# First weights ahead of most row tiles, pooling rows and pooling weights at other times, in a streaming-encoder step

### What does this kernel compute?

```python
h = rmsnorm(x, g)
q, k, v, ga, u, gb, mg = split(h @ w_in)          # 8 blocks of 1024 columns
att = stick_breaking(q, k, v)                     # 8 heads x 128, strictly causal
#   A[t,s] = sigmoid(z_ts) * prod_{s<j<t} (1 - sigmoid(z_tj))
pb  = multi_scale_pool(u, buf, w_pool) * pool_scale   # 4 groups x 256, windows 2/4/8/16
#   buf: the 15 rows before (zeros for a prompt, state_pool for the sampled stream)
m = sigmoid(mg_a) * ((att * silu(ga)) @ w_br_a) + sigmoid(mg_b) * ((pb * silu(gb)) @ w_br_b)
y = rmsnorm(x + m @ w_out, final_g)
# also returned: k, v and the last 15 rows of u, of both kinds of stream
```

### What was edited?

- Eleven buffers in place of eight take the first rows. The reads of rows 4 to 15 wait until W0 holds head 0's weights (64 counts of its semaphore); rows 0 to 3 don't.
- In sequence 0 ScalarE copies the transposed rows from PSUM to hT; VectorE did so. For sequence 1 VectorE still does.
- The first pooling weights (W2) are issued behind the last projection of head 0, not after the 11th row; W1 is still issued after row 14. In sequence 0 the pooling halves start with head 1 and not with head 0, and head 6, which had none, has half 5.
- A next set of pooling weights is issued behind the GpSimd sums of the last chunk, not at its projection.
- The pooling rows spt are read behind row 3 at the start, into a place within GBT, and transposed before sequence 0's attention; before, they were read and transposed ahead of sequence 1's attention.

```diff
--- before.py
+++ after.py
@@ -18,11 +18,12 @@
 SCALE = 128.0 ** -0.5
 EPS = 1e-6
 MASKV = -240.0
-NXS = 8
+NXS = 11
 NXL = 3
 NO = 6
 GS = 8
-HALVES = {0: [0], 1: [1], 2: [2], 3: [3], 4: [4], 5: [5], 6: [], 7: [6, 7]}
+HALVES = [{0: [], 1: [0], 2: [1], 3: [2], 4: [3], 5: [4], 6: [5], 7: [6, 7]},
+          {0: [0], 1: [1], 2: [2], 3: [3], 4: [4], 5: [5], 6: [], 7: [6, 7]}]
 
 
 class Eng:
@@ -175,7 +176,6 @@
     part_d = offs["at"]
     kTc = [alloc("kTc%d" % i, [128, GS, 128], BF16) for i in range(NCU)]
     cst = [alloc("cst%d" % i, [128, GS, 128], BF16) for i in range(NCU)]
-    spt = nc.alloc_sbuf_tensor_at("spt", [16, D], F32, offset=(part_d + 31) // 32 * 32)
 
     offs["at"] = region
     wout = alloc("wout", [128, KC, D], BF16)
@@ -198,6 +198,7 @@
     fg_bc = alloc("fg_bc", [128, D], F32)
     ob = [alloc("o%d" % i, [128, D], F32) for i in range(NO)]
     assert offs["at"] <= region
+    spt = nc.alloc_sbuf_tensor_at("spt", [16, D], F32, offset=gb_at + 8192)
 
     psZ = [nc.alloc_psum_tensor("psZ%d" % i, [128, 1024], F32) for i in range(2)]
     psO = nc.alloc_psum_tensor("psO", [128, 512], F32)
@@ -297,12 +298,12 @@
     x_fill = [0] * (NXS + NXL)
     x_read = [(0, 0)] * (NXS + NXL)
 
-    def plan_xin(s, tt, mt):
+    def plan_xin(s, tt, mt, w0=0):
 
         b = tick("xfirst") % NXS if s == 0 else NXS + tick("xlate") % NXL
         x_fill[b] += 1
         xin_q.append(add("xin", s=s, tt=tt, n=b, rows=128 if tt < TT else DS,
-                         x=dict(fill=x_fill[b], mt=mt, sq=x_read[b][0], hn=x_read[b][1], pod=count.get("pout", 0))))
+                         x=dict(fill=x_fill[b], mt=mt, sq=x_read[b][0], hn=x_read[b][1], w0=w0, pod=count.get("pout", 0))))
 
     def plan_stats(s, tt):
 
@@ -430,9 +431,9 @@
             p = dict(g=g, tc=tc, wd=wd, t0=t0, uh=Uhist if tc < NQ else Uhist_s, fix=tc == 0, n=tick("pool"), s=s)
             end = half % 2 == 1 and tc == cs[-1][0]
             for j in range(2):
-                pieces = group("u", s, 0, u, tc, t0, wd, ("u", s, g, tc, j), last=end and j == 1, j=j, p=p)
-
-                def pool(p=p, j=j):
+                pieces = group("u", s, 0, u, tc, t0, wd, ("u", s, g, tc, j), j=j, p=p)
+
+                def pool(p=p, j=j, end=end):
                     x = dict(p, u=ready[("u", s, g, p["tc"], j)], lev=count.get("lev", 0), nfix=count.get("fix", 0),
                              zp_before=zp_of.get(p["n"] - 1), k=2 * p["n"] + j)
                     count["lev"] = x["lev"] + g + (1 if p["fix"] else 0)
@@ -440,6 +441,8 @@
                         count["fix"] = x["nfix"] + 1
                     p["x%d" % j] = x
                     add("pool", s=s, g=g, j=j, x=x)
+                    if end and j == 1:
+                        load_next(u.slot)
 
                 def pbf(p=p, j=j):
                     add("pbf", s=s, g=g, j=j, x=p["x%d" % j])
@@ -485,7 +488,7 @@
         x = dict(src=[ready[("ga", s, h, tc)] for tc in range(NQ + (1 if s == LAST else 0))])
         add("silu", s=s, h=h, wd=T + (DS if s == LAST else 0), x=x)
         silu_done[(s, h)] = tick("silu") + 1
-        for half in HALVES[h]:
+        for half in HALVES[min(s, 1)][h]:
             for f in gate_groups(s, half):
                 f()
 
@@ -578,7 +581,7 @@
 
         def head_extras(h):
             gr = proj_groups(s, h + 1) if h + 1 < NH else []
-            bg = [pool_groups(s, half) for half in HALVES[h]]
+            bg = [pool_groups(s, half) for half in HALVES[min(s, 1)][h]]
             flat = []
             for b in bg:
                 flat += b
@@ -802,34 +805,37 @@
             order = ([TT] if s == LAST else []) + list(range(TT))
             plan_xin(s, order[0], 0)
             add("gload", s=s, x=dict(mt=0))
-            for k in range(1, NXS - 1):
-                plan_xin(s, order[k], 0)
+            for k in range(1, NXS):
+                plan_xin(s, order[k], 0, 0 if k < 4 else 64)
+                if k == 3:
+                    add("sload")
             add("seq", s=s, x=dict(out=None))
             gi = 0
             plan_stats(s, order[0])
             for k in range(len(order)):
-                if k + NXS - 1 < len(order):
-                    plan_xin(s, order[k + NXS - 1], 0)
                 if k + 1 < len(order):
                     plan_stats(s, order[k + 1])
+                if k + NXS < len(order):
+                    plan_xin(s, order[k + NXS], 0)
                 plan_turn()
-                if k in (11, 14):
-                    load_next(2 if k == 11 else 1)
-                    plan[-1].x = dict(hn=k)
+                if k == 14:
+                    load_next(1)
+                    plan[-1].x = dict(hn=k, use=None)
                 while gi < len(prj) and gi < (k - 3) * len(prj) / 16:
                     run_pieces(prj[gi])
                     gi += 1
-            add("scales")
             while gi < len(prj):
                 run_pieces(prj[gi])
                 gi += 1
+            load_next(2)
+            plan[-1].x = dict(hn=count["norm"], use=PU[(s, 0)].last)
+            add("scales")
+            for half in range(2):
+                add("spool", half=half, use=pj_bank())
         else:
             add("seq", s=s, x=dict(out=last_out["u"]))
             for it in prj:
                 run_pieces(it)
-        if s == LAST:
-            for half in range(2):
-                add("spool", half=half, use=pj_bank(), x=dict(hn=count["norm"]))
         plan_attention(s)
         rest = plan_merge(s)
         plan_out(s, s + 1 if s + 1 < NSEQ else None, *rest)
@@ -1108,6 +1114,11 @@
                                  bias=EPS).then_inc(s_stat, 1)
                     w.wait_ge(s_stat, 3 * p.n + 2)
                     e.activation(out=rsT[0:r, p.j:p.j + 1], in_=rsT[0:r, p.j:p.j + 1], func=AF.Exp, scale=-0.5).then_inc(s_stat, 1)
+                elif p.kind == "norm_ev" and p.s == 0:
+                    u = p.use
+                    w.wait_ge(full[u.b], u.f)
+                    e.activation(out=hT[:, :, p.tt * 128:p.tt * 128 + p.rows], in_=pst3(u.b)[:, :, 0:p.rows],
+                                 func=AF.Copy).then_inc(free[u.b], 1)
                 elif p.kind == "nsq":
                     r = p.rows
                     if p.n > 1:
@@ -1202,7 +1213,7 @@
                     w.wait_ge(full[t.b], t.f)
                     e.scalar_tensor_tensor(out=hn[k][0:r, :], in0=xt[x["b"]][0:r, :], scalar=rsT[0:r, p.j:p.j + 1], in1=g_bc[0:r, :],
                                            op0=ALU.mult, op1=ALU.mult).then_inc(s_hn, 1)
-                elif p.kind == "norm_ev":
+                elif p.kind == "norm_ev" and p.s > 0:
                     w.wait_ge(full[u.b], u.f)
                     e.tensor_copy(out=hT[:, :, p.tt * 128:p.tt * 128 + p.rows], in_=pst3(u.b)[:, :, 0:p.rows]).then_inc(free[u.b], 1)
                 elif p.kind == "q_ev":
@@ -1330,6 +1341,8 @@
                         w.wait_ge(full[u.b], u.f)
                     if x is not None:
                         w.wait_ge(s_hn, x["hn"])
+                        if x["use"] is not None:
+                            w.wait_ge(full[x["use"].b], x["use"].f)
                     for j, (src, c0) in enumerate(p.u.src):
                         e.dma_start(out=W[p.u.slot][:, :, j, :], in_=src[:, :, c0:c0 + 128]).then_inc(s_w[p.u.slot], 16)
                 elif p.kind == "consts":
@@ -1427,14 +1440,14 @@
                 elif p.kind == "gload":
                     w.wait_ge(s_mt, x["mt"])
                     e.dma_start(out=g_bc[:], in_=norm_g.partition_broadcast(128)).then_inc(s_g, 16)
-                elif p.kind == "spool" and p.half == 0:
-                    w.wait_ge(s_hn, x["hn"])
+                elif p.kind == "sload":
                     e.dma_start(out=spt[0:POOLBUF, :], in_=spool).then_inc(s_spt, 16)
                 elif p.kind == "xin":
                     w.wait_ge(s_mt, x["mt"])
                     w.wait_ge(s_pod, 16 * x["pod"])
                     w.wait_ge(s_square, x["sq"])
                     w.wait_ge(s_hn, x["hn"])
+                    w.wait_ge(s_w[0], x["w0"])
                     src = xs[:, :] if p.tt == TT else xp[p.s, p.tt * 128:(p.tt + 1) * 128, :]
                     e.dma_start(out=xt[p.n][0:p.rows, :], in_=src).then_inc(s_x[p.n], 16)
                 elif p.kind == "kv_ev":
```

### Where does the old version spend its time?

The page is one execution under the profiler, slowest core; times in us unless marked ns, Lnnn a source line. Parts: engine busy times, 40 slices in busy tenths (PEclk is TensorE's granted clock), DMA queues, the critical chain, the costliest instruction groups (busy, mean ns, idle before and its releaser), DMA issues.

```text
span 2197.9 us, 36680 instructions; the slowest of 8 cores (2178.7 to 2197.9 us)
## 1 busy us (share of the span) xinstructions
PE 1943.9 (88%) x11784; PEld 1011.9 (46%) x11784; DVE 984.0 (45%) x1909; ACT 1161.8 (53%) x1537; POOL 605.7 (28%) x894
## 2 busy tenths in 40 slices
PE   2699999999897799999779989999998886899998
PEld 1454454454443244454445545545555442444443
DVE  3455554554542311356635545464545423321226
ACT  3166667776776533213246666676766756211124
POOL 1243233222202223321033434334233122223210
PEclk9899999999999999999989999999999999999999
DMA  7903413512515256559543654437366344234217
GB/s 164 123 25 44 62 30 44 67 31 40 68 35 63 19 114 115 90 116 227 181 50 52 71 60 61 57 50 84 51 72 76 57 64 39 23 39 39 20 68 259
DMA packets 327600, 162.01 MB, mean 74 GB/s; under 512 B 240572, under 2 KB 312252, under 8 KB 327416
## 3 DMA queue, kind: packets, MB, share of 16 engines
q0 software_dynamic: 238208, 63.45, 30.8%
q1 hardware_dynamic: 89208, 96.22, 14.4%
HBM read 171.77 MB, written 51.30 MB: 101 GB/s over the span
## 4 chain that ended last, share of the span: by engine, by line
PE 73%; ACT 7%; DMA 6%; issue 6%; DVE 4%; POOL 2%; SPq 1%; DVEq 0%; ACTq 0%; POOLq 0%
PE psP L918 11%; PE psZ L1070 10%; PE psP L1070 8%; PE psP L929 8%; PE psZ L997 6%; PE psP L958 5%; PE psO L1053 5%; PE psZ L1010 5%; PE psZ L1026 5%; ACT AT L1148 4%; PE psO L1070 3%; DMA W<-w_in 2%; DVE acc L1283 2%; DMA y_p<-o 2%; PE psZ L1082 1%
## 5 line engine op out<-in xcount | busy, mean ns | idle before, releaser
L1148 ACT ACTIVATE AT<-psZ 128x1024 bf16<-128x1024 f32 (+3 forms) x344 | 304.6, 885 | 283.1 <-PE psZ L1026 255.3
L1283 DVE TENSOR_TENSOR acc<-acc,SP 128x512 bf16<-128x512 bf16 (+3 forms) x584 | 262.6, 450 | 411.4 <-ACT SP L1143 380.6
L918 PE MATMUL psP<-hT,W 128*128 128x512 bf16 (+1 forms) x1792 | 395.1, 356 | 28.4 <-DMA W<-w_in 10.7
L1136 ACT ACTIVATE E<-psZ 128x1024 f32<-128x1024 f32 (+3 forms) x344 | 304.1, 884 | 112.2 <-PE psZ L997 57.2
L1143 ACT ACTIVATE SP<-E 128x1024 bf16<-128x1024 f32 (+3 forms) x344 | 313.6, 912 | 0.2
L929 PE MATMUL psP<-W,hT 128*128 128x256 bf16 x2048 | 259.1, 274 | 5.2 <-DVE qT L1211 2.7
L1334 POOL DMA_DIRECT2D W<-w_in x128 | 114.0, 904 | 476.2 <-PE psP L918 279.9
L918 PEld LDWEIGHTS psP<-hT,W 128*128 128x128 bf16 x1792 | 158.1, 98 | 188.4 <-issue 38.9
L997 PE MATMUL psZ<-qT,kT 128*128 128x512 bf16 (+3 forms) x640 | 179.2, 351 | 62.0 <-ACT AT L1148 61.7
L929 PEld LDWEIGHTS psP<-W,hT 128*128 128x128 bf16 x2048 | 198.5, 98 | 58.5 <-issue 10.0
L1026 PE MATMUL psZ<-acc,negones 128*128 128x512 bf16 (+3 forms) x576 | 160.8, 345 | 50.7 <-DVE acc L1283 49.3
(11 more groups left out here) (156 smaller groups left out, 2568.9 us busy)
## 6 DMA issues: line engine op xcount, KB each, us to landing
W<-w_in POOLq DMA_DIRECT2D x128, 256.0 KB, 8.2
k_p<-kvst SPq DMA_DIRECT2D x128, 128.0 KB, 1.9
v_p<-kvst SPq DMA_DIRECT2D x128, 128.0 KB, 2.1
xt<-xp SPq DMA_DIRECT2D x32, 512.0 KB, 4.5
o<-xp SPq DMA_DIRECT2D x32, 512.0 KB, 5.9
y_p<-o SPq DMA_DIRECT2D x32, 512.0 KB, 5.1
xs<-xp SPq DMA_DIRECT2D x16, 512.0 KB, 15.0
cst<-ck POOLq DMA_DIRECT2D x32, 256.0 KB, 7.1
```

The source lines that it names most:

```text
L918: ins = e.matmul(ps[u.b][:, 0:p.wd], lhsT=W[p.u.slot][:, kc, col, :], rhs=hT[:, kc, p.t0:p.t0 + p.wd], start=kc == 0, stop=kc == KC - 1)
L1136: e.activation(out=E[i % 2][0:K, a:b], in_=psZ[z.b // 2][0:K, a:b], func=AF.Exp).then_inc(s_e, 1)
L1148: e.activation(out=ATb[0:K, a:b], in_=psZ[z.b // 2][0:K, a:b], func=AF.Exp).then_inc(free[z.b], 1)
L1283: e.tensor_tensor(out=un["out"][0:K, a0:a0 + n], in0=un["in"][0:K, a0:a0 + n], in1=sp[0:K, off:off + n], op=ALU.add).then_inc(s_acc, 1)
```

### What were the times without the change?

| what | before |
|---|---|
| three times, us | 2191.8, 2385.28, 2492.12 |
| median, us | 2385.28 |
| profiled execution, us | 2199.41 |
| its span on the slowest core, us | 2197.9 |
| spans of the 8 cores, us | 2178.7 to 2197.9 |
| busy share: TensorE / ScalarE / VectorE / GpSimd | 88% / 53% / 45% / 28% |
| granted TensorE clock by core | 0.980 to 0.983 |
| moved by DMA | 162.01 MB |

### What was predicted before the run?

TensorE was taken as the bound, 88% busy outside its waits at the two sequence starts, so what leaves there shifts everything behind. 2191.8 - 19 (start) - 12 (seam) + 4 (handovers) = 2165 us, range 2142 to 2183.

### Did it help?

Run time stayed within half a per cent, down by 0.27%.

The changed kernel takes 0.9973 of the time of the kernel before, with a 95% interval of [0.9963, 0.9983]: medians 2187.4 and 2194.15 us over nine runs each. That is faster by 5.9 us (0.0027 x 2194.15); 27 us were forecast, and 2165 us with a range to 2183. Some executions of both kernels are disturbed and several per cent longer, which moved the first median of before to 2385.28 us; the ratios leave them out. The profiled execution took 2187.4 us.

What follows compares the result with a forecast made beforehand.

Steps and rivals of the forecast that it cites:

- the start: Start of sequence 0 up to the attention: opening near 84 us, not 103.3 (112.1 less 8.8 of moved gate matmuls), saving 19 us.
- the seam: Start of sequence 1: TensorE's 12.0 us wait for spt goes whole, as the read lies a thousand us earlier; transposes only move.
- the handovers: Five handovers of pooling weights: issuing behind the sums delays them 4 to 6 us; most have slack, so 4 us added.
- three sets of weight issues ahead of the zeroing: GpSimd queue at the attention's opening: three sets of four issues, 3.5 us each, ahead of zeroing acc; attention starts near 84.
- the opening of the attention: Attention's start in sequence 0: 112.1 us before, 103.3 without 8.8 us of gate matmuls moved to head 1; near 84 after.
- The first links: Start of sequence 0: weights at 25 us with four rows ahead, then row 4's turn, some 8 us, so first projection at 33.
- the row loop: Loop over sequence 0's rows, tied to VectorE: put at 40 us once twelve copies leave it, ending near 73.
- The copies: Row loop of sequence 0, VectorE busy 19.1 of 20 us in 60 to 80: twelve copies of 0.69 us leave it.
- The hold of rows 4 to 15: First DMA reads: with only four rows ahead, not about twelve in one mix, first weights estimated at 25 us.

### Why was the prediction wrong?

**The main cause of the small gain is the order of work on GpSimd, which gave back most of what the start and the seam had won.** The change issues each next set of pooling weights behind the last chunk's sums, and puts twelve weight issues ahead of the first zeroing of acc, the running sum that the attention needs to open. With the first order undone the kernel took 0.9923 of the time before, with the second 0.9943, with both 0.9878, against 0.9973 with neither: 26.8 us of gain in place of 5.9.

The forecast was 27 us, but that the kernel without the two orders gains just this is luck. The forecast's sum had 4 us for the handovers in it, and at the opening three sets of weight issues ahead of the zeroing. Without them it would have been some 37 us (27 + 4 + 6.4 us for the eight issues that went behind the zeroing, 3.5 + 2.9). The 21 us by which it missed lie in three terms: 11 in the start, 7 in the handovers, 3 in the seam.

**Handovers, where the weight slot W2 gets the next pooling group's columns, priced at 4 us: they cost about 11.** The forecast said that the sums delay the weights by 4 to 6 us and that most handovers have slack. Both held: in sequence 1 the issue came 13.7 us ahead of the gate matmuls that use the weights before and 9.3 after, by the mean of the cores, and at four of the six handovers (the forecast counted five) the weights still land 11 us or more ahead of the gates on every core. What failed is the price of the other two, and a cost that had no term. Before, in head 2 of sequence 1, the last of the four loads landed at most 3.3 us before the gate matmuls began, and on three of the eight cores the gates already waited, 0.8 to 4.0 us. The chunk with the sampled stream's rows comes last there, so the issue now also waits for VectorE's copy of it and the sums. After, the gates of heads 2 and 4 of sequence 1 wait 3.8 and 3.3 us by the mean of the cores, up to 8.1 on one, and these two stages are 8.6 us longer together; with the issue put back they are as before. The landing times were in the trace of before, so these two places could have been priced from it. The cost without a term is in sequence 0: there the late issue, 3.5 us of GpSimd's time, holds up the zeroing of acc. With the issue put back heads 2 and 4 were 2.0 and 1.7 us shorter, though a later head took that back.

**The start, priced at 19 us: about 8 are left for it (5.9 + 11.0 of the handovers - 9.2 of the seam = 7.7, a rest and no run of its own), and the step that failed is its two ends.** The forecast took the opening of the attention before from the profile's slowest core, 112.1 us, less 8.8 us of gates that only move: 103.3. That core was the latest of eight at this point. The mean core had its first matmul on acc at 105.5, so 96.7 without the gates. After, it stood at 90.3 and not at the forecast 84: 6.4 us saved. The first links held: weights at 25.7 us (forecast 25), first projection at 34.3 (33). Then the row loop took longer than the 40 us forecast: the issues behind its last projections came 44.2 us after the first projection (78.5 - 34.3). The queue of issues before the zeroing was foreseen in the sum, but as a delay to accept; zeroing ahead of eight of the twelve saved 6.6 us. Not foreseen was that the silu and its table loads on ScalarE would have no gate matmuls beside them, a wait of 4.11 us where 2.49 had been; that the gates' leaving causes it is read from the trace and was not run.

**The copies, taken as 12 x 0.69 us (8.3 us) off a loop tied to VectorE.** With the copies back on VectorE the kernel took 0.9990 in place of 0.9973, 3.7 us, and the attention opened 6.0 us later by the mean of the cores. So the step was right in kind and too large. VectorE, with the copies on it, is full only in part of the loop (on the slowest core 7.00 us of 7 from 40 to 47, 15.80 of 20 from 60 to 80), and what the move saves is part waits of TensorE for the row product and the copies (9.0 us to 6.4 in the 48 us behind the first projection), part its clock, as told below.

**The seam, priced at 12 us: right in kind, 9.2 by itself.** Reading and transposing the pooling rows early, alone on the kernel before, gave 0.9958. The 12.0 us were again read from the slowest core; by the mean of the eight it was 10.3 us.

**The hold of rows 4 to 15 was right and larger than it looked.** Without it the changed kernel took 1.0027, 11.8 us more: all sixteen row tiles then land ahead of the first weights, which come at 44.6 us.

**The cores differ, but that explains little of the 21 us.** In the profiled execution after, the four slowest cores (2181.5 to 2185.4 us) waited 8 to 12 us at the two handovers of sequence 1 together, the other four (2166.2 to 2172.3 us) 3 to 6. Yet over the executions that the ratios rest on the slowest core stood 8.4 us above the mean of the eight after, and 7.4 and 7.7 us in the two later sets of before: the spread grew by about 1 us. The forecast took its profile to agree with its base of 2191.8 us; the profiled execution took 2199.41, so part of what was read from it was that execution's own.

Not run alone was the pooling halves' move by a head. With both orders undone heads 0 to 6 of sequence 0 take 563.1 us, against 564.5 before and 573.9 in the changed kernel, so little is left for it to explain.

### What carries over to other kernels?

Before a load is issued later, read in the trace by how much it landed before its use, at each place and on each core: a slack of 3.3 us at best doesn't pay for sums put in front, however much the other places have. On an engine that both issues loads and clears accumulators, what the critical engine waits for next belongs first; the order of one queue was worth 21 us here, at unchanged work. And read a stage's start from several cores before pricing it, and hold the profiled execution against the median: the slowest core of one profile shows its own bad luck as well as the kernel (112.4 us where the mean was 105.5, in an execution 5.3 us over its median).

### What did the runs show of the hardware that was not expected?

Row tiles in front of the weights cost them about 1.6 us each (512 KB a tile): the weights landed at 25.7 us with four row tiles landed ahead of them, at 38.0 in the kernel before with twelve, and at 44.6 with eleven buffers and no hold, where all sixteen were ahead, by the mean of the cores. The Trainium skill, page "DMA: Bandwidth & Descriptors", section "Queues, rings and completion order", says that each DMA engine takes turns between the queues it has work for, a packet at a time. The trace agrees in so far as the weights, on GpSimd's queue, come the sooner the earlier SyncE's queue of rows runs dry.

A wait of TensorE costs more than its length. In the changed kernel TensorE stood idle for 7.49 us from 1287.0 us on; the granted clock was 0.50 from 1291.0 to 1297.7 us, the lower of its two levels (1.2 and 2.4 GHz), and the 32 gate matmuls took 8.65 us, where they took 7.07 with the weights issued early. At the opening eight matmuls of 128x512 took 3.35 us behind the waits, at a granted clock of 0.50 from 86.1 to 96.2 us, against 1.89 us at 78.80 us in the same trace at 1.00. The 3.62 us of the first projection remain open: the row of its stretch reads 1.00.

The place of the copies shows in the clock too. In the three traced kernels that copy the transposed rows on VectorE (the one before among them) the granted clock fell to 0.50 for the first time at 46 to 56 us on every core, for 3.4 or 6.8 us, around a wait of TensorE of 2.3 to 2.5 us for a copy. In the five that copy on ScalarE (the changed kernel among them) it stayed at 1.00 for 44 us from its first record (34 to 52 us) on every core, through the loop over the rows; in the changed kernel the wait at that place is 1.5 us.
